# Turning the second norm's rows by DMA transposes instead of on TensorE

## What was changed

The second norm's rows are turned by DMA. SyncE issues two DMA transposes per block, each from half of the block's columns into four feature blocks of X, once the block is scaled and the merge has read that part of X. ScalarE and VectorE then apply scale and shift in X, in place. TensorE's transposes are gone. ScalarE's parts of the last six stand behind MLP groups 27, 31, ... 47 in the place of 1, 3, ... 11; VectorE's parts keep their order.

```diff
 # SyncE
                 w.wait_ge(s_sb, 34)
+                def o_turn(t):
+
+                    w.wait_ge(s_y2g, 8 * (t // 4) + 8)
+                    w.wait_ge(s_osc, t + 1)
+                    for h in range(2):
+                        sp.dma_start_transpose(out=X[:, 4 * h:4 * h + 4, t * 128:(t + 1) * 128], in_=o_xs(t)[:, h, :]).then_inc(ot[t // 4], 16)
+
                 for t in range(16):
                     o_store(t)
+                    if t >= 2 and t % 2 == 0:
+                        o_turn(t - 2)
+                        o_turn(t - 1)
                     if t + 8 < 16:
...
                         o_load(t + 8)
-                w.wait_ge(s_osc, 15)
+                o_turn(14)
+                o_turn(15)
 # TensorE
-                def o_tpart(g, kp):
-                    b = 6 + kp % 2
...
-                    for kk in range(2):
-                        for ti in range(4):
-                            w.wait_ge(s_osc, 4 * g + ti + 1)
-                            i = pe.transpose(ptb[b][:, kk * 512 + ti * 128:kk * 512 + (ti + 1) * 128],
-                                             blk(o_xs(4 * g + ti), 2 * kp + kk), ident[:, :])
-                    i.then_inc(s_oT, 1)
...
-                    if t >= 6:
-                        o_tpart((t - 6) // 4, (t - 6) % 4)
...
-                        if g % 2 == 1 and mb == 0 and n_pend < len(PEND):
-                            o_tpart(*PEND[n_pend])
-                            n_pend += 1
...
-                                    w.wait_ge(s_oaT, 16) if tt == 0 else w.wait_ge(s_ovT, 16)
+                                    w.wait_ge(s_qk, 16)
 # ScalarE
                 def o_tpart(g, kp):
-                    w.wait_ge(s_oT, 4 * g + kp + 1)
+                    w.wait_ge(ot[g], 128)
                     w.wait_ge(s_vm, 32)
-                    for kk in range(2):
-                        k = 2 * kp + kk
-                        u_evict(6, kk, X[:, k, g * 512:(g + 1) * 512], k, 16, 24, s_oaT)
+                    for k in (2 * kp, 2 * kp + 1):
+                        u = X[:, k, g * 512:(g + 1) * 512]
+                        act.activation(out=u, in_=u, func=AF.Identity, scale=mT[:, 16 + k:17 + k], bias=mT[:, 24 + k:25 + k]).then_inc(s_oaT, 1)
...
-                        if g % 2 == 1 and mb == 0 and n_pend < len(PEND):
+                        if g >= 24 and g % 4 == 3 and mb == 0 and n_pend < len(PEND):
 # VectorE
                 def o_tpart(g, kp):
-                    w.wait_ge(s_oT, 4 * g + kp + 1)
...
+                    w.wait_ge(ot[g], 128)
+                    w.wait_ge(s_vm, 32)
+                    for k in (2 * kp, 2 * kp + 1):
+                        u = X[:, k, g * 512:(g + 1) * 512]
+                        dve.tensor_scalar(out=u, in0=u, scalar1=mT[:, 16 + k:17 + k], scalar2=mT[:, 24 + k:25 + k], op0=ALU.mult,
+                                          op1=ALU.add).then_inc(s_ovT, 1)
 # GpSimd
-                            w.wait_ge(s_oT, 16 if g else 1)
+                            w.wait_ge(ot[3 if g else 0], 128)
```

More of the change, by code:

```diff
@@ L197, in build_program @@
         s_om, s_osq, s_ovr, s_ors, s_osc = sem("o_mm"), sem("o_squared"), sem("o_var"), sem("o_rstd"), sem("o_scaled")
-        s_oT, s_oaT, s_ovT = sem("o_transposed"), sem("o_u_act"), sem("o_u_dve")
+        ot = [sem("o_turned%d" % i) for i in range(4)]
+        s_oaT, s_ovT = sem("o_u_act"), sem("o_u_dve")
         ol = [sem("o_landed%d" % i) for i in range(10)]
@@ L916, in pe_program @@
                     o_step(t)
-                n_pend = 0
                 for mb in range(2):
@@ L1578, in o_tpart @@
                 def o_tpart(g, kp):
-                    w.wait_ge(s_oT, 4 * g + kp + 1)
-                    for kk in range(2):
-                        k = 2 * kp + kk
-                        u_evict(7, kk, X[:, k, g * 512:(g + 1) * 512], k, 16, 24, s_ovT)
+                    w.wait_ge(ot[g], 128)
[4 more added lines that the diff above has]
+                                          op1=ALU.add).then_inc(s_ovT, 1)
                 def o_step(t, b):
```

## What the kernel has to compute

```python
h = h + g1 * jnp.einsum('bsd,de->bse', merged, w_o[l])
u2 = _rmsnorm(h, norm2_w[l]) * (1.0 + sc2) + sh2        # D_MODEL = 1024
hid = jnp.square(jax.nn.relu(jnp.einsum('bsd,df->bsf', u2, w_ff1[l])))   # D_FF = 4096
h = h + g2 * jnp.einsum('bsf,fd->bsd', hid, w_ff2[l])
return _rmsnorm(h, final_norm_w)
```

## Where the time went without the edit

| What | Value |
|---|---|
| median of 3 runs | 1288.08 us (1285.7 to 1420.82) |
| profiled execution | 1288.73 us, span 1287.2 us |
| TensorE busy | 1216.1 us (94% of the span) |
| VectorE, ScalarE, GpSimd busy | 513.4, 410.8, 483.4 us |
| TensorE's share of the chain that ended last | 85% |
| w_ff chunk, issue to landing | 10.3 us (median) |

### One profiled run, no edit

How to read it: one execution, slowest core, us unless ns; L and a number is a source line. 1 busy time by engine, 2 the same in 40 slices (tenths; PEclk the granted TensorE clock), 3 DMA queues, 4 the chain that set the end, 5 groups by cost and what they waited for, 6 DMA issues and landing times.

```text
span 1287.2 us, 18315 instructions; the slowest of 8 cores (1280.2 to 1287.2 us)
## 1 busy us (share of the span) xinstructions
PE 1216.1 (94%) x6224; PEld 577.1 (45%) x6224; DVE 513.4 (40%) x966; ACT 410.8 (32%) x713; POOL 483.4 (38%) x501
## 2 busy tenths in 40 slices
PE   2578999999999999998989999999999999999997
PEld 0244544444344455554434444544444444444444
DVE  5556567776222267776116333510000450000145
ACT  2354543222111146666322222343310123331012
POOL 1268000100100079996744222366630236662012
PEclk8779999999999999999999999999999999999999
DMA  9949900965834321111991223995546449946223
GB/s 166 196 141 210 169 15 1 130 93 73 121 47 62 45 47 25 34 26 34 145 189 36 98 99 77 196 171 88 76 68 92 110 141 176 134 66 94 46 98 124
DMA packets 103052, 127.45 MB, mean 99 GB/s; under 512 B 21552, under 2 KB 86064, under 8 KB 102960
## 3 DMA queue, kind: packets, MB, share of 16 engines
q0 software_dynamic: 67632, 70.26, 39.5%
q1 hardware_dynamic: 33024, 47.89, 12.5%
q10 hardware_dynamic: 2304, 8.13, 1.6%
HBM read 175.54 MB, written 16.78 MB: 149 GB/s over the span
## 4 chain that ended last, share of the span: by engine, by line
PE 85%; DMA 7%; DVE 3%; issue 2%; POOL 2%; ACT 1%; DVEq 0%; POOLq 0%; ACTq 0%; SPq 0%
PE PS L494 81%; DMA ring<-w_in 7%; PE PS L793 1%; PE PS L884 1%; DMA scr<-x_pre 1%; PE PS L782 1%; PE PS L794 1%; PE PS L563 0%; POOL ring L1698 0%; PE PS L527 0%; ACT Z L996 0%; PE PS L758 0%; PE PS L769 0%; PE PS L755 0%; POOL rstd L1703 0%
## 5 line engine op out<-in xcount | busy, mean ns | idle before, releaser
L494 PE MATMUL PS<-X,ring 128*128 128x512 bf16 x2560 | 566.7, 379 | 5.1 <-ACT scr L1133 4.5
L494 PEld LDWEIGHTS PS<-X,ring 128*128 128x128 bf16 x2560 | 249.5, 98 | 304.2 <-issue 7.7
L494 PE MATMUL PS<-ring,Z 128*128 128x512 bf16 (+1 forms) x912 | 206.5, 381 | 5.6 <-DMA ring<-w_in 2.9
L494 PEld LDWEIGHTS PS<-ring,Z 128*128 128x128 bf16 x912 | 89.5, 99 | 111.3 <-issue 14.1
L494 PE MATMUL PS<-Y,ring 128*128 128x512 bf16 x512 | 123.2, 387 | 7.9 <-DMA ring<-w_in 5.0
L1650 DVE TENSOR_TENSOR AR<-PS,G_t 128x512 f32<-128x512 f32 x16 | 11.1, 692 | 294.7 <-PE PS L494 294.7
L1227 ACT ACTIVATE scr<-PS 128x512 f32<-128x512 f32 x128 | 76.3, 597 | 140.5 <-PE PS L494 130.9
L494 PE MATMUL PS<-ring,X 128*128 128x512 bf16 x512 | 117.8, 379 | 0.2
L494 PE MATMUL PS<-ring,Y 128*128 128x512 bf16 (+1 forms) x528 | 113.6, 373 | 0.0
L494 PEld LDWEIGHTS PS<-Y,ring 128*128 128x128 bf16 x512 | 50.3, 99 | 69.2 <-issue 12.1
L1841 POOL TENSOR_TENSOR Z<-scr 128x512 bf16<-128x512 f32 x64 | 66.9, 1048 | 38.0 <-ACT scr L1227 37.9
(11 more groups left out here) (177 smaller groups left out, 1299.4 us busy)
## 6 DMA issues: line engine op xcount, KB each, us to landing
ring<-w_ff POOLq DMA_DIRECT2D x32, 1024.0 KB, 10.3
ring<-w_in POOLq DMA_DIRECT2D x17, 1024.0 KB, 23.2
ring<-w_ada POOLq DMA_DIRECT2D x12, 1024.0 KB, 13.2
scr<-x_main SPq DMA_DIRECT2D x23, 512.0 KB, 11.6
scr<-h1s SPq DMA_DIRECT2D x32, 256.0 KB, 3.9
y<-scr ACTq DMA_DIRECT2D x15, 512.0 KB, 4.3
h1s<-scr SPq DMA_DIRECT2D x12, 512.0 KB, 5.7
scr<-x_pre SPq DMA_DIRECT2D x8, 512.0 KB, 14.4
```

The costliest lines, as they stand in the source:

```text
L494: return pe.matmul(out, lhsT, rhs, start=k == 0, stop=k == last)
```

## On the chip

The kernel now needs 1.1% more time.

| | before | after |
|---|---|---|
| median of the runs | 1287.83 us | 1305.49 us |
| range | 1285.7 to 1420.82 us | 1299.18 to 1381.67 us |
| ratio | | 1.0107, 95% interval 1.0091 to 1.0124 |
| span of a core in the profiled execution, median of eight (from the list of cores) | 1283.3 us | 1294.85 us |

The change makes the kernel about 1.1% slower, some 14 us. The ratio leaves out one disturbed run of the kernel before (1420.82 us) and two of the changed kernel (1356.57 and 1381.67 us, each with four cores at a lower clock); without them the medians are 1287.7 and 1300.2 us.

A forecast was written before the change was run, and what follows sets the result against it. The prediction took TensorE to bound the stretch: 1288 - 7.2 for the removed transposes + 3 for a stall gave 1284 us, stated as 1283 since the stall may vanish, range 1278 to 1292.

The forecast's parts named there:

- 16 groups of 0.45 us: TensorE's chain from 740 to 880 us: removing 16 groups of eight identity transposes takes 7.2 us off.
- ScalarE wait at block 14: ScalarE waits there until blocks 8 to 11 are turned, first ReLUs behind it; TensorE stalls about 3 us, once.
- the weights themselves were in no danger: MLP weight loads beside the DMA transposes: weights have tens of us in hand.
- within 2% of before: Whole kernel: time after the change within 2% of before, chance 0.93.
- when TensorE runs out of banks: After step 12, TensorE can go on for three steps and six MLP groups of 1.73 us, about 21 us.
- the size of ScalarE's wait: At block 14: the first ReLU comes about 24 us after step 12, stalling TensorE about 3 us.
- 5 us to scale the blocks: Ahead of the transposes: block 11 is scaled some 5 us after step 12.
- 5 of issue: SyncE, after block 11 is scaled: four transposes to a pair of blocks take some 5 us to issue.
- 10 to 12 of landing: Transposes ahead of ScalarE's block 14 wait, with DMA engines full: landing takes 10 to 12 us.
- 3 of ScalarE: After the transposes land: ScalarE needs 3 us before the first ReLU comes.
- a forecast stall of 3: TensorE at the MLP's start: one stall of about 3 us, which may vanish.
- a way to a slower time: Full DMA window: transposes land in 30 us rather than 10, holding ScalarE and ReLUs 20 us more; 1304 us.

## Afterwards

### Why the prediction was wrong

**Main cause.** The kernel went from 1287.83 to 1305.49 us by the medians, with a ratio of 1.0107, some 14 us, because TensorE, which had no wait in this stretch, now stands idle for 16.1 us at the start of the MLP (14.7 to 18.2 us on the eight cores). The DMA transposes fall into the time when weight loads fill the DMA engines. SyncE then needs 3 to 4 us on average to issue one, against 1.2 us, and ScalarE waits for them ahead of the ReLUs that free TensorE's PSUM banks. With four weight chunks loaded after the last 1/rms of the output blocks, and nothing else altered, four transposes were issued in 5.3 us instead of 14.8, the stall was gone, and the kernel took 1281.72 us, faster than before (0.9962, interval 0.9948 to 0.9976). Of the 14 us the traces account for 11.6: -7.2 for the removed transposes, +16.1 for the stall and +2.7 for a lower clock after it.

**What was right.** That 16 groups of 0.45 us, 7.2 us in all, come off TensorE's chain: with the stall out of the way the median core was 7.85 us shorter than before. That full DMA engines would make ScalarE wait at block 14 for the transposes of blocks 8 to 11, with the first ReLUs behind it, once, and that the weights themselves were in no danger. The time also stayed within 2% of before, which had a chance of 0.93. Also when TensorE runs out of banks: 21 us after the output projection of block 12 (step 12) was predicted, and the wait began at 838.3 us, 20.7 after VectorE's last addition of step 12 could start (817.6).

**The step that failed: the size of ScalarE's wait, by the time to issue the transposes.** The prediction had the first ReLU 24 us after step 12; it was done 36.6 us after (854.2). The sum of the prediction was 5 us to scale the blocks, 5 of issue, 10 to 12 of landing and 3 of ScalarE. Measured on core 2:

- blocks 10 and 11 were scaled after 3.2 us (820.8);
- SyncE was still issuing the transposes of blocks 8 and 9 (11.3 us) and two stores, and came to them 5.7 us later (826.5). The prediction had no such term. With 5 us of issue for blocks 8 and 9, begun at 813.6, SyncE would have been free at about 820;
- issue took 14.8 us for four. This is the term that was mis-sized: 5 us rested on 1.2 us for one, read in the retention stage at a DMA share of 0.15, and was carried to a stretch with a share of 1.0 or more. The prediction stretched the landing for the load, and left the issue as it was;
- the last landed 9.8 us after that (851.1), about as forecast;
- ScalarE needed 3.1 us for its part, a square and the ReLU.

The kernel before, core 5, in both stretches (busy time of PE, granted clock, DMA share, GB/s):

```profile
500.00:600.00 100.00, 98.34 (x604) 1.00 0.15 30
...
800.00:840.00 40.00, 40.00 (x228) 1.00 1.03 192
```

Against the forecast the terms are off by -1.8, +5.7, +9.8, -1.2 (from 11) and +0.1 us. These 12.6 us more, on a forecast stall of 3, account for the measured 16.1 within 0.5 us.

The prediction also named a way to a slower time: transposes that land in 30 us rather than 10, behind stores on one queue, hold ScalarE for 20 us more, for 1304 us. It had the right place but not the right step, and its time lay outside the stated range. On this core no transpose took more than 17.1 us from the start of its issue to its landing, the time that was missing lay in the issue, and with the loads put off and the same stores on the queue four transposes were issued in 5.3 us. The wait was 13 us longer than forecast and not 20. That 1304 stands so near to the median of 1305.49 us is luck: 1288 - 7.2 + 16.1 + 2.7 is 1299.6.

**What was missed.** First, a second wait of about the same length: the first ReLU overwrites the buffer from which block 13's rows are stored, and that store stood behind the transposes in SyncE's program. With the parts of the second norm for blocks 8 to 11 (those of ScalarE and VectorE at blocks 14 and 15) moved behind the MLP's first groups the kernel still took 1298.83 us, with stalls of 13.3 to 15.5 us on the eight cores. With the store moved ahead alone, in one run, TensorE still stood for 16.3 to 19.9 us. With both the stall was 1.2 to 7.5 us and the time 1286.19 us. Second, the clock, for which the prediction had no term: the granted clock was 0.57 over the 20 us with the stall, part of them at 1.2 GHz, and the matmuls after it lost 2.7 us.

**What bears on the slow issue.** The page of the profile counts 17,408 packets and 4.2 MB more on SyncE's queue, which is 544 packets of 241 bytes for one transpose; the weight loads' packets have 70.26 MB / 67,632 = 1,039 bytes. The Trainium skill, DMA: Bandwidth & Descriptors, section "Queues, rings and completion order", says that a DMA engine takes turns between its queues by whole packets. If the profile's packets are those of the rule, a queue with small packets moves less for each turn than the one beside it. The trace does not contradict this, and does not show it: from 790 to 900 us a transpose of 128 KB took 11.3 us to land, in the median, and a store of 512 KB took 10.4, but with the loads put off it was 2.6 and 3.5 us, so four times the bytes cost little more there too. The h1 stores on the same queue are not the cause by themselves, as the same stores stood there when four transposes took 5.3 us. Whether they add to it beside the weight loads was not measured (a variant with the stores of blocks 10 to 15 cut to an eighth of their columns has no time), nor whether the packets' size or the bare number of transposes makes it.

### What to carry to other kernels

An issue that takes 1.2 us in a quiet stretch is not a constant: read it beside the DMA traffic that it will have, and count the issuing engine's program as a chain of its own, with the stores that stand behind. When work is moved off the bottleneck onto DMA, look at which loads can give way: here the first of four weight chunks could be asked for some 20 us later (at 831 instead of 810 us) with no wait for them, and the 7.2 us came back whole only when they went later. And before one wait is taken away, look for the next on the same instruction: two waits of about equal length hide each other.

### What the runs showed of the hardware

- A DMA transpose of 128x512 bf16 (128 KB) holds SyncE as long as one of twice the width: 1.20 us at least, against 1.22 us; a plain store of 512 KB held it 0.33 us.
- With weight loads in flight one such issue took up to 5.2 us on core 2 and 6.0 us on core 4, and the four of a pair of blocks (8 to 11) 10.7 to 16.3 us on the eight cores of the changed kernel; with the loads put off they took 5.0 to 5.6 us.
- Median landing from 790 to 900 us, with the loads in flight, was 11.3 us for a transpose and 10.4 us for a store of four times the bytes; with the loads put off, from 812 to 826 us, it was 2.6 and 3.5 us.
- An idle time of 16 us brought the granted clock down to 0.50, and 2.7 us were lost after it.
